# Scores of two steps in a row on TensorE in mixers A and C, then the fills and values of both, with C's bias matmuls ahead

## The chip, the cores and the metric

The kernel runs on all 8 cores of one Trainium2 chip. Cores 0 to 3 each take one of the four noisy samples, cores 4 to 7 four of the sixteen prompt sequences each; all run the same program, and nothing is exchanged between them. The metric is the device time of the slowest core, in microseconds (us), as a median over runs.

## The reference

One inference step of four layers. Each core has 1024 tokens of width 1024. In each layer three attention mixers read one projection of the normed input; their outputs are projected, gated, summed and added to the stream, and an MLP follows.

```python
for l in range(DEPTH):                                   # 4 layers
    h = rmsnorm(xs, g_norm1[l]) * (1.0 + ms[1]) + ms[0]
    qa, ka, va, qb, kb, vb, qc, kc, vc, gates = project(h, w_in[l], b_gate[l])
    oa = diff_attention(qa, [ka, cache_a_k], [va, cache_a_v], lam, ...)   # A: 8 heads of Q and K, 4 of V (128 wide)
    ob = gqa_attention(qb, [kb, cache_b_k], [vb, cache_b_v])              # B: 8 heads on 2 of K and V
    oc = neighbourhood_attention(qc, kc, vc, cache_c_k, cache_c_v, rel_bias[l])  # C: 8 heads, window of 8 rows
    xs = xs + ms[2] * merge(oa, ob, oc, gates, ...)
    xs = xs + ms[5] * sq_relu_mlp(rmsnorm(xs, g_norm2[l]) * (1.0 + ms[4]) + ms[3], w_ff1[l], w_ff2[l])

# C: the scores with the latent keys carry a learned relative bias, those with context keys don't
s_lat = einsum('brqhd,brkhd->bhrqk', qg, kg) * scale + bias
s_ctx = einsum('brqhd,bkhd->bhrqk', qg, k_ctx) * scale
p = softmax(concatenate([s_lat, s_ctx], axis=-1), axis=-1)
```

## The kernel before

Each layer has a head (projections of A), the attention stream, a merge, the output projection and the MLP. The stream is a list of 216 steps a layer, `STEPS`: 80 for A, 80 for B, 56 for C. A step is the scores of two heads (a tile of Q, one head on each half of the partitions) with keys, 512 columns a head. A unit is a tile of Q and a half of the queries: 10 steps in A and B, 7 in C. The first two steps of a unit are with the context keys. In C the other five are with latent keys and get the relative bias: for each head one matmul with an identity matrix and 512 columns (L708) opens the sum in PSUM, and the scores (L713) are added to it. The scores' matmuls use 64 rows of the array a head; all other matmuls use 128.

The order of TensorE's work in the stream is written out by hand in `pe_stream`. For each step n it issues the scores of n (`pe_scores`), then the fills that stand in a table for n, then the values of an earlier step. Fills are pieces of other work: projections for B and C (two matmuls of 512 columns each, L808 and L819), the rotation (L788) and square sums (L792) of B's heads, transposes of a finished unit (L798), and the modulation of the MLP and the next layer (sixteen one-column matmuls, L599). Values (L754, eight matmuls a step) follow the scores by three steps, and the first step of a unit by four, so in each unit one step has no values and the next has sixteen matmuls.

PSUM has 8 banks. Scores use banks 0 to 3: step n writes banks 2(n % 2) and 2(n % 2) + 1, so the scores of n wait until ScalarE has taken the exponential of n - 2:

```python
            if i >= 2:
                pe.wait_ge(EXP.sem, EXP.at(l, i - 2))
```

Values are summed in banks 4 to 6, and only once: the first values of a unit wait until VectorE has read the sums of the unit before (in A L1255 to L1263, then `wait_values_read`). Fills use banks 4 to 7.

ScalarE takes for each step one exponential of 1024 columns (L1019 without a bias column, L1022 with one) into a ring of six buffers. In A it also does the square (L1027), the logarithm (L1031) and the power (L1036) of the unit's norm, and for each of B's projected tiles a logarithm and a power (L1043, L1050). VectorE reads the values, copies each projected tile out of PSUM (for B four operations a tile, L1306 to L1312), sums the unit's squares (L1272), and in C multiplies the probabilities of the steps at the window's edge with row masks (L1227). Each engine works through its own program in the order of the steps. In the text, slot n is what stands in `pe_stream` between the scores of n and those of n + 1.

## Time and profile before

| | |
|---|---|
| median of 3 runs | 2905.79 us |
| lowest and highest run | 2903.8 and 3182.3 us |
| profiled execution | 2900.73 us, its slowest core spans 2899.7 us |
| spans of the cores | 2892.7 to 2899.7 us, mean granted clock of TensorE 0.995 to 0.997 |
| TensorE busy (core 1) | 2786.5 us, 96% |
| ScalarE busy | 1544.1 us, 53% |
| VectorE busy | 1328.7 us, 46% |

One execution is profiled on its slowest core. Times in the trace count from the first instruction. TensorE's matmuls are pipelined and their recorded ends overlap the next ones, so its busy share says little; the distance from one start to the next tells what a matmul costs. A timeline row joins like instructions that follow each other: start, length to the end of the last, engine, line, operation, what it writes and reads, and their number; in brackets the idle time ahead and what ended it.

### The profile page before, as it was taken

The numbers are of one execution on the slowest core, as the hardware profiler recorded it, in microseconds if no ns is written. First come the engines' busy times: TensorE is split into PE (matmuls) and PEld (weight loads), VectorE is DVE, ScalarE is ACT, GpSimd is POOL, SyncE is SP. The second block draws the span as 40 slices with busy tenths as digits, with TensorE's granted clock in tenths as the row PEclk, the third lists the DMA queues.
The fourth block names the chain that finished last, engine by engine and source line by source line (L and its number), as shares of the span: only waits on it lengthen the run. The fifth ranks groups of instructions, "written<-read, shape, count | busy, mean of one in ns | idle before, by whom it ended". The sixth has DMA issues, their size and how long they took to land.

```text
span 2899.7 us, 57689 instructions; the slowest of 8 cores (2892.7 to 2899.7 us)
## 1 busy us (share of the span) xinstructions
PE 2786.5 (96%) x21024; PEld 1367.4 (47%) x21024; DVE 1328.7 (46%) x2263; ACT 1544.1 (53%) x1971; POOL 146.1 (5%) x282
## 2 busy tenths in 40 slices
PE   3999999999999999999999999999999999999998
PEld 1455444444455544444445554444444555444443
DVE  1675444541367444453156635444216754445412
ACT  2698852531379973253058897234216988625311
POOL 0000000000000000000000000000001000000000
PEclk9999999999999999999999999999999999999999
DMA  9555354344374454433346516444334751243432
GB/s 192 121 111 102 70 88 84 73 80 79 70 150 82 92 99 72 91 73 74 73 99 124 103 57 109 77 76 81 74 72 110 126 105 48 51 80 73 87 73 73
DMA packets 80556, 259.09 MB, mean 89 GB/s; under 512 B 21408, under 2 KB 30752, under 8 KB 61344
## 3 DMA queue, kind: packets, MB, share of 16 engines
q0 software_dynamic: 50912, 207.18, 40.8%
q1 hardware_dynamic: 29376, 48.23, 4.7%
q8 instruction: 182, 2.98, 0.4%
q14 instruction: 86, 0.70, 0.1%
HBM read 420.59 MB, written 41.94 MB: 160 GB/s over the span
## 4 chain that ended last, share of the span: by engine, by line
PE 88%; DVE 4%; issue 3%; DMA 2%; ACT 2%; DVEq 0%; ACTq 0%; POOL 0%; SPq 0%; POOLq 0%
PE psall L892 15%; PE psall L905 15%; PE psall L838 11%; PE psall L754 9%; PE psall L713 8%; PE psall L808 7%; PE psall L848 6%; PE psall L876 4%; PE psall L819 2%; PE psall L645 2%; PE psall L708 2%; PE psall L599 1%; DMA wring<-w_mod 1%; DMA xT_s<-xT 1%; ACT pring L1019 1%
## 5 line engine op out<-in xcount | busy, mean ns | idle before, releaser
L1022 ACT ACTIVATE pring<-psall,sm_s 128x1024 bf16<-128x1024 f32 x480 | 524.5, 1119 | 90.9 <-PE psall L713 83.7
L905 PE MATMUL psall<-arena,wring 128*128 128x512 bf16 x2048 | 452.5, 379 | 0.0
L892 PE MATMUL psall<-hT_s,wring 128*128 128x512 bf16 x2048 | 444.0, 379 | 0.0
L1019 ACT ACTIVATE pring<-psall 128x1024 bf16<-128x1024 f32 x384 | 390.4, 1024 | 51.6 <-PE psall L713 46.6
L754 PEld LDWEIGHTS psall<-arena,pring 128*128 128x128 bf16 x6912 | 346.3, 98 | 143.7 <-issue 50.3
L754 PE MATMUL psall<-arena,pring 128*128 128x65 bf16 (+1 forms) x6912 | 407.5, 203 | 5.6 <-DVE raw L1263 2.7
L838 PE MATMUL psall<-hT_s,wring 128*128 128x512 bf16 x1536 | 362.8, 379 | 0.0
L713 PE MATMUL psall<-arena 64*128 64x256 bf16 (+1 forms) x2560 | 339.4, 314 | 12.8 <-ACT pring L1019 6.4
L941 ACT ACTIVATE sqb<-xT_s 128x512 bf16<-128x512 f32 x144 | 88.5, 625 | 488.8 <-DVE xT_s L1410 443.7
L1078 ACT ACTIVATE rf<-psall,sm_s 128x512 f32<-128x512 f32 x192 | 131.9, 687 | 356.8 <-PE psall L838 356.7
L892 PEld LDWEIGHTS psall<-hT_s,wring 128*128 128x128 bf16 x2048 | 200.4, 98 | 241.8 <-issue 1.2
L905 PEld LDWEIGHTS psall<-arena,wring 128*128 128x128 bf16 x2048 | 200.4, 98 | 241.6
L1425 DVE TENSOR_TENSOR arena<-rf 128x512 bf16<-128x512 f32 x256 | 177.0, 692 | 248.6 <-ACT rf L1096 248.6
L1096 ACT ACTIVATE rf<-psall 128x512 f32<-128x512 f32 x256 | 152.6, 596 | 259.5 <-PE psall L892 255.3
L1410 DVE SCALAR_TENSOR_TENSOR xT_s<-psall,mT,xT_s 128x512 f32<-128x512 f32 x128 | 95.7, 750 | 415.1 <-PE psall L905 368.3
L808 PE MATMUL psall<-hT_s,wring 128*128 128x512 bf16 x832 | 252.6, 385 | 5.7 <-DVE arena L1342 3.2
L838 PEld LDWEIGHTS psall<-hT_s,wring 128*128 128x128 bf16 x1536 | 149.6, 98 | 178.3
L848 PE MATMUL psall<-arena,wring 128*128 128x512 bf16 x768 | 197.2, 379 | 0.0
L713 PEld LDWEIGHTS psall<-arena 64*128 64x128 bf16 x2560 | 93.5, 93 | 166.7 <-issue 120.4
L1394 DVE TENSOR_TENSOR raw<-psall,rf 128x512 f32<-128x512 f32 x128 | 88.5, 692 | 150.9 <-PE psall L848 145.5
L645 PE MATMUL psall<-hT_s,wring 128*128 128x512 bf16 x512 | 120.6, 386 | 3.4 <-ACT hT_s L958 2.9
L876 PE MATMUL psall<-arena,wring 128*128 128x512 bf16 x512 | 119.6, 379 | 0.0
(108 smaller groups left out, 2336.0 us busy)
## 6 DMA issues: line engine op xcount, KB each, us to landing
wring<-w_ff POOLq DMA_DIRECT2D x64, 1024.0 KB, 8.5
wring<-w_mod POOLq DMA_DIRECT2D x48, 1024.0 KB, 13.6
wring<-w_gb POOLq DMA_DIRECT2D x48, 768.0 KB, 6.8
wring<-w_qkv POOLq DMA_DIRECT2D x28, 1024.0 KB, 9.1
nv<-stage SPq DMA_DIRECT2D x72, 256.0 KB, 2.4
nkT<-stage SPq DMA_DIRECT2D x72, 256.0 KB, 2.1
wring<-w_o POOLq DMA_DIRECT2D x8, 1024.0 KB, 8.5
nf<-rbx POOLq DMA_DIRECT2D x16, 448.0 KB, 14.0
```

The lines of the kernel that those rows point to most:

```text
L645: mm = pe.matmul(bank(name), wv[:, k, j * 128:(j + 1) * 128], hT[:, k, h * 512:(h + 1) * 512], start=k == 0, stop=k == 7)
L713: mm = pe.matmul(ps[:, 2 * (i % 2) + x, o:o + n], KT(mix, st.j, kt * 128, (kt + 1) * 128)[p, :], QT(mix, st.j, st.qp * 512 + q0, st.qp * 5 ...
L754: mm = pe.matmul(value_sums(mix, x, c), pring[:, i % NP, x, e:e + 128], V_and_one(mix, kt, st.j, x), start=st.first and opens, stop=st.las ...
L808: mm = pe.matmul(out, wv[:, k, j * 128:(j + 1) * 128], hT[:, k, h * 512:(h + 1) * 512], start=k == 0, stop=k == 7)
L838: i = pe.matmul(bank(("G", l, c, h, br)), gv[:, k, c % 2 * 128:(c % 2 + 1) * 128], hT[:, k, h * 512:(h + 1) * 512], start=k == 0, stop=k == 7)
L848: i = pe.matmul(bank(("B", l, c, h, br)), bv[:, k, c % 2 * 128:(c % 2 + 1) * 128], OT(br * 4 + k, h * 512, (h + 1) * 512), start=k == 0, s ...
L876: mm = pe.matmul(bank(("O", l, c, h)), wv[:, k, (c % 4) * 128:(c % 4 + 1) * 128], YT(k, h * 512, (h + 1) * 512), start=k == 0, stop=k == 7)
L892: mm = pe.matmul(bank(("F", l, j, h)), wv[:, k, j % 4 * 128:(j % 4 + 1) * 128], hT[:, k, h * 512:(h + 1) * 512], start=k == 0, stop=k == 7)
L905: mm = pe.matmul(bank(("E", l, c, h)), wv[:, j, :], arena[:, j * 1024 + h * 512:j * 1024 + (h + 1) * 512], start=j == 0, stop=j == 31)
L1019: act.activation(out=pring[:, i % NP, :, :], in_=ps[:, 2 * (i % 2):2 * (i % 2) + 2, :], func=AF.Exp, scale=0.125).then_inc(EXP.sem, EXP.do ...
L1022: act.activation(out=pring[:, i % NP, :, :], in_=ps[:, 2 * (i % 2):2 * (i % 2) + 2, :], func=AF.Exp, bias=smc("mb", st.col), scale=0.125). ...
L1425: dve.tensor_tensor(out=arena[:, j * 1024 + h * 512:j * 1024 + (h + 1) * 512], in0=rf[:, n % 4, :], in1=rf[:, n % 4, :], op=ALU.mult).then ...
```

## The change

`pe_scores` is split: `pe_scores_open` holds the waits and C's bias matmuls, `pe_scores` the scores themselves. `pe_stream` treats B's steps as before. For A and C it goes by pairs: with n even it issues the scores of n and n + 1, then fills and values of n, then fills and values of n + 1. Where both steps of a pair in C have a bias (16 pairs a layer), both bias groups come first, then both scores. No instruction is added or left out, and the other engines' programs are unchanged.

```diff
--- before.py
+++ after.py
@@ -172,6 +172,13 @@
 
 STEPS = attention_steps("A") + attention_steps("B") + attention_steps("C")
 NA, NB, NC = 80, 80, 56
+
+
+def biased(i):
+
+    return STEPS[i].mix == "C" and STEPS[i].parts[0][0] < 8
+
+
 NS = len(STEPS)
 LAG = 3
 
@@ -674,7 +681,7 @@
                     pe_rotate(pe, l, turned)
                     turned += 1
 
-        def pe_scores(pe, l, i):
+        def pe_scores_open(pe, l, i):
 
             st = STEPS[i]
             mix = st.mix
@@ -696,8 +703,7 @@
                     pe.wait_ge(KRD.sem, KRD.at("P", l, "C", "k", st.j, 1))
                 if st.g == 0:
                     pe.wait_ge(s_ck[MIXES.index(mix)], 16 * (l + 1))
-            cbias = mix == "C" and st.parts[0][0] < 8
-            if cbias:
+            if mix == "C" and st.parts[0][0] < 8:
                 if st.qp == 0 and STEPS[i - 1].parts[0][0] == 9:
                     pe.wait_ge(s_rb[st.j % 2], 16 * (2 * l + st.j // 2 + 1))
                 k1, q0, _, _ = st.parts[0]
@@ -706,6 +712,12 @@
                     t = ECt(2 * st.j + x, u0, u0 + 128)
                     b = bass.AP(t.tensor, t.offset, [list(t.ap[0]), [128, 2], [1, 256]])
                     pe.matmul(ps[:, 2 * (i % 2) + x, :], identb[:, :], b, start=True, stop=False)
+
+        def pe_scores(pe, l, i):
+
+            st = STEPS[i]
+            mix = st.mix
+            cbias = mix == "C" and st.parts[0][0] < 8
             for kt, q0, n, o in st.parts:
                 stop = not cbias or o + n == 512
                 for x in range(2):
@@ -822,7 +834,18 @@
 
         def pe_stream(pe, l):
             for n in range(NS):
-                pe_scores(pe, l, n)
+                if STEPS[n].mix == "B":
+                    pe_scores_open(pe, l, n)
+                    pe_scores(pe, l, n)
+                elif n % 2 == 0 and biased(n) and biased(n + 1):
+                    pe_scores_open(pe, l, n)
+                    pe_scores_open(pe, l, n + 1)
+                    pe_scores(pe, l, n)
+                    pe_scores(pe, l, n + 1)
+                elif n % 2 == 0:
+                    for i in (n, n + 1):
+                        pe_scores_open(pe, l, i)
+                        pe_scores(pe, l, i)
                 for f in FILLS[l][n]:
                     pe_fill(pe, l, f)
                 if VALUES[n]:
```

On TensorE, in mixer A, the steps 2 to 5 of a steady unit. Before (L713 scores, L808 projection, L754 values):

```order
L713 MATMUL psall<-arena 128x512 x2
L808 MATMUL psall<-hT_s,wring 128x512 x2
L754 MATMUL psall<-arena,pring 128x129 x8
L713 MATMUL psall<-arena 128x512 x2
L808 MATMUL psall<-hT_s,wring 128x512 x2
L713 MATMUL psall<-arena 128x512 x2
L808 MATMUL psall<-hT_s,wring 128x512 x2
L754 MATMUL psall<-arena,pring 128x129 x16
L713 MATMUL psall<-arena 128x512 x2
L808 MATMUL psall<-hT_s,wring 128x512 x2
L754 MATMUL psall<-arena,pring 128x129 x8
```

The same work after the change, where the lines are L725, L820 and L766:

```order
L725 MATMUL psall<-arena 128x512 x4
L820 MATMUL psall<-hT_s,wring 128x512 x2
L766 MATMUL psall<-arena,pring 128x129 x8
L820 MATMUL psall<-hT_s,wring 128x512 x2
L725 MATMUL psall<-arena 128x512 x4
L820 MATMUL psall<-hT_s,wring 128x512 x2
L766 MATMUL psall<-arena,pring 128x129 x16
L820 MATMUL psall<-hT_s,wring 128x512 x2
L766 MATMUL psall<-arena,pring 128x129 x8
```

The scores of steps 3 and 5 moved ahead of the fills and values of steps 2 and 4; between the last values of one unit (the x8 behind the first projection) and the first of the next (x16) one group of scores stands where two stood.

On TensorE, in mixer C, steps 30 to 33 of a layer, with what each matmul waits for. Before (L708 bias, L713 scores, L754 values; exp_done is the exponential's count):

```order
L708 MATMUL psall<-nf,identb 128x512 [waits exp_done,ld_rb0]
L708 MATMUL psall<-nf,identb 128x512
L713 MATMUL psall<-arena 128x256 x4
L754 MATMUL psall<-arena,pring 128x65 [waits exp_done]
L754 MATMUL psall<-arena,pring 128x65 x7
L708 MATMUL psall<-nf,identb 128x512 [waits exp_done]
L708 MATMUL psall<-nf,identb 128x512
L713 MATMUL psall<-arena 128x256 x4
L708 MATMUL psall<-nf,identb 128x512 [waits exp_done]
L708 MATMUL psall<-nf,identb 128x512
L713 MATMUL psall<-arena 128x256 x4
```

After, the same stretch (L714 bias, L725 scores, L766 values):

```order
L714 MATMUL psall<-nf,identb 128x512 [waits exp_done,ld_rb0]
L714 MATMUL psall<-nf,identb 128x512
L714 MATMUL psall<-nf,identb 128x512 [waits exp_done]
L714 MATMUL psall<-nf,identb 128x512
L725 MATMUL psall<-arena 128x256 x8
L766 MATMUL psall<-arena,pring 128x65 [waits exp_done]
L766 MATMUL psall<-arena,pring 128x65 x7
L714 MATMUL psall<-nf,identb 128x512 [waits exp_done]
L714 MATMUL psall<-nf,identb 128x512
L714 MATMUL psall<-nf,identb 128x512 [waits exp_done]
L714 MATMUL psall<-nf,identb 128x512
L725 MATMUL psall<-arena 128x256 x8
```

The second bias group of a pair, which waits for the exponential of the step just before the pair, moved ahead of the first step's scores.

## Rows read from the trace of the kernel before

**Rows 1.** The chain that ended last (section 4 of the page), by engine.

```profile
PE 88%; DVE 4%; issue 3%; DMA 2%; ACT 2%; DVEq 0%; ACTq 0%; POOL 0%; SPq 0%; POOLq 0%
```

**Rows 2.** Busy time by stretch: four units of A; C dense; C light, layers 1, 3.

```profile
core 1: us, PE busy (x) PEld busy (x) DVE busy (x) ACT busy (x) POOL busy (x), PEclk, DMA share, GB/s
863.24:914.07 50.83, 49.56 (x619) 30.43 (x616) 36.77 (x76) 47.20 (x61) 2.12 (x4) 1.00 0.49 92
1022.90:1064.05 41.15, 40.36 (x451) 19.12 (x450) 22.04 (x39) 29.75 (x28) 2.11 (x4) 1.00 0.47 86
1064.05:1099.00 34.95, 32.35 (x495) 16.81 (x491) 16.17 (x34) 29.10 (x29) 2.64 (x5) 1.00 0.75 130
2472.74:2505.80 33.06, 29.71 (x383) 14.08 (x380) 16.22 (x29) 28.91 (x29) 1.59 (x3) 1.00 0.36 63
```

**Rows 3.** TensorE in order of time, mixer A, layer 1 (start us, us, engine, line, operation).

```profile
878.11 0.61 PE L754 MATMUL psall<-arena,pring 128*128 128x129 bf16 x8
...
880.62 1.07 PE L754 MATMUL psall<-arena,pring 128*128 128x129 bf16 x16
881.62 0.39 PE L713 MATMUL psall<-arena 64*128 64x512 bf16 x2
881.94 0.60 PE L808 MATMUL psall<-hT_s,wring 128*128 128x512 bf16 x2
882.38 0.62 PE L754 MATMUL psall<-arena,pring 128*128 128x129 bf16 x8
882.93 0.39 PE L713 MATMUL psall<-arena 64*128 64x256 bf16 x4
```

**Rows 4.** ScalarE in order of time, the same unit, same columns.

```profile
883.70 1.01 ACT L1019 ACTIVATE pring<-psall 128x1024 bf16<-128x1024 f32 x1
884.60 1.11 ACT L1022 ACTIVATE pring<-psall,sm_s 128x1024 bf16<-128x1024 f32 x1
885.89 0.30 ACT L1031 ACTIVATE ss<-ss,epsl 128x4 f32<-128x4 f32 x1 [0.17 <-DVE ss L1272]
886.09 1.09 ACT L1022 ACTIVATE pring<-psall,sm_s 128x1024 bf16<-128x1024 f32 x1
...
890.08 1.04 ACT L1019 ACTIVATE pring<-psall 128x1024 bf16<-128x1024 f32 x1
```

**Rows 5.** VectorE in order of time, the same unit.

```profile
880.05 0.42 DVE L1263 TENSOR_TENSOR raw<-psall,rr 128x256 f32<-128x256 f32 x1
...
882.65 0.69 DVE L1306 COPY rf<-psall 128x512 f32<-128x512 f32 x1 [1.32 <-PE psall L808]
...
885.12 0.68 DVE L1272 TENSOR_REDUCE ss<-rs 128x4 f32<-128x512 f32 x1
```

**Rows 6.** TensorE in order of time, mixer C, layer 1, light part.

```profile
1066.24 0.59 PE L708 MATMUL psall<-nf,identb 128*128 128x512 bf16 x2 [0.24 <-ACT pring L1019]
1066.77 0.39 PE L713 MATMUL psall<-arena 64*128 64x256 bf16 x4
1067.09 0.42 PE L754 MATMUL psall<-arena,pring 128*128 128x65 bf16 x8
...
1068.49 0.59 PE L708 MATMUL psall<-nf,identb 128*128 128x512 bf16 x2 [0.21 <-ACT pring L1019]
```

**Rows 7.** ScalarE in order of time, the same place.

```profile
1067.32 1.02 ACT L1019 ACTIVATE pring<-psall 128x1024 bf16<-128x1024 f32 x1 [0.41 <-PE psall L713]
1068.43 2.25 ACT L1022 ACTIVATE pring<-psall,sm_s 128x1024 bf16<-128x1024 f32 x2
1070.92 1.02 ACT L1019 ACTIVATE pring<-psall 128x1024 bf16<-128x1024 f32 x1 [0.24 <-PE psall L713]
```

**Rows 8.** Busy time and granted clock in two stretches of layer 0 (columns as in 2).

```profile
230.00:234.00 4.00, 3.04 (x48) 1.65 (x48) 3.90 (x8) 3.91 (x7) 0.00 (x0) 1.00 0.01 4
234.00:238.00 4.00, 3.82 (x40) 2.15 (x40) 1.09 (x5) 2.04 (x3) 0.53 (x1) 0.57 0.17 66
```

## The prediction, made before the changed kernel was run

> **What bounds the kernel now.** I read the chain that ended last first [rows 1]: TensorE holds 88% of it, so a stage costs what its TensorE program costs, unless another engine is nearly as long there. Then the stretches of the attention stream [rows 2], where the change acts. Steps are numbered from 0 within a mixer; a pair is (n, n+1) with n even; exp(n) is ScalarE's exponential of step n. Mixer A repeats in units of 10 steps; four steady units of layer 1 last 50.83 us, 12.71 each, with ScalarE busy 47.20 of the 50.83. In mixer C the first 28 steps of a layer (41.15 us) carry projection fills in nearly every step and TensorE is dense; the last 28 steps carry few and take 34.95 us in layer 1 and 33.06 us in layer 3. So A is nearly balanced between two engines, and in both mixers it matters when an exponential can start, not only how much TensorE has to do.
>
> Four durations carry the sum, read as distances between starts, since the recorded ends of matmuls overlap:
> - A change between full matmuls and the half-row matmuls of the scores costs 0.10 us each way. Into scores: eight value matmuls to the next scores are 0.55 us, sixteen are 1.00, so eight are 0.45 [rows 3]. Out of scores: 0.32 us to a fill, where one 512-column matmul lasts 0.22 [rows 3]. The same into scores in C: bias to scores 0.53 for two matmuls of 0.22 [rows 6].
> - Scores start to their exponential start, when ScalarE is free: 0.55 us [rows 6, 7].
> - End of an exponential to the first matmul that waits for it: 0.15 us (1068.34 to 1068.49) [rows 6, 7].
> - Exponentials in a row start 0.90 us apart after one without a bias column [rows 4] and about 1.0 after one with it; the last one of a row lasts 1.02 or 1.11 to its end [rows 4, 7].
>
> **The switches saved.** A merged pair enters and leaves the scores once where it did so twice: 0.20 us of TensorE's time. In A all 40 pairs of a layer merge, in C 24 of 28 (in the pair of steps 8 and 9 of each 14 a bias stands between the scores, and nothing merges). TensorE's own saving is 40 x 4 x 0.20 = 32 us in A and 24 x 4 x 0.20 = 19 us in C, 51 in all. The TensorEngine Tiling page of the Trainium skill (Tiling Modes, Key Properties) says that a change of tiling mode drains TensorE; the 0.10 us rows agree with it. By that rule alone the kernel would gain the 51 us. By the rows of the waits it doesn't, as follows.
>
> **The wait that moves.** Scores of step n+1 write the two banks that exp(n-1) reads. Before, fills and values of step n stood between scores n and scores n+1 and covered that exponential. Now the wait stands directly behind step n, and fills and values of both steps, and the next pair's scores, are queued behind it.
>
> **C, pairs of two biased steps.** There are 16 a layer. The bias matmul of step n+1 is what waits for exp(n-1), and it now stands ahead of scores n. So nothing of the new pair can reach ScalarE until exp(n-1) has ended, and ScalarE stands still meanwhile. The loop from the end of exp(n-1) to the end of exp(n+1): wake 0.15, second bias up to scores n 0.53, scores to exponential 0.55, two exponentials 0.90 + 1.11 (or 1.0 + 1.02): 3.24 us [rows 4, 6, 7]. TensorE's work of such a pair without projections is 2 x 0.43 of bias + 0.10 + 2 x 0.22 of scores + 0.10 + 2 x 0.25 of values, about 2.0, and with projections in both steps 2.9, so the loop ends last in both.
> - Light part (28 steps): of 14 steps four pairs take 3.24, 12.96. The pair of two context steps takes two exponentials in a row, 1.8. In steps 8 and 9 only exp(9) starts late, 0.15 + 0.53 + 0.55 + 1.11 = 2.34 from the end of exp(7). In steps 6 and 7 the bias of step 6 waits for exp(4), which ends 0.9 ahead of exp(5), so exp(6) comes 1.23 - 0.9 = 0.33 late: 0.33 + 1.0 + 1.02 = 2.35. Together 19.5, twice 39.0. Against 34.95 in layer 1 (layers 0 and 2 are like it) and 33.06 in layer 3 [rows 2]: 3 x 4.05 + 5.9 = +18 us.
> - Dense part: eight pairs at 3.24 to 3.4 where TensorE's own 3.1 held before, +2; the three other kinds of pair lose their second switch and go down to ScalarE's pace, -1.5. Net +0.5 a layer, +2 us.
> C together: +20 us. Lower bound +12, if the dense part keeps 2 us more a layer of its saved switches (24 x 0.20 = 4.8 a layer are saved in all of C); upper bound +26, if VectorE's masks and reads, which now come bunched, add 1.5 a layer.
>
> **A.** Only scores n+1 wait; scores n go ahead of it, so ScalarE has an exponential to start at once. But TensorE stands at the pair's second scores, and all fills and values come after. One unit then closes over this chain: exp(1) ends, 0.15 to scores 3, 0.32 to the projection, 0.44 to the values of slot 2, which are the last of the unit before. VectorE reads their sums, and the next unit's first values start 2.51 us after those began (878.11 to 880.62, with the read ending at 880.47) [rows 3, 5]; before, two scores with a switch each lay in that time beside two projections, now one switch less does. Sixteen value matmuls 0.90, then the projection of slot 5; from its start to ScalarE's small logarithm of the row sums are 3.95 us (881.94 to 885.89), since VectorE makes its four operations on that projection ahead of the sum [rows 3 to 5]. Then 0.20 to exp(8) and 5.03 to the end of exp(11) [rows 4]. Sum 0.15 + 0.32 + 0.44 + 2.51 + 0.90 + 3.95 + 0.20 + 5.03 = 13.50 against 12.71: +0.79. Over 7 of 8 units (the first is bound by two whole value projections) and 4 layers: +22 us.
> If the two VectorE terms don't end last, the chain runs over scores 4 to 6: 0.15 + 0.32 + 1.33 + 0.10 + 0.22 + 0.32 + 2.23 + 0.10 + 0.55 = 5.32 to exp(6), and 7.42 to the end of exp(11) (883.70 to 891.12) [rows 4]: 12.74, no change. So A lies between 0 and +22; below nothing by at most the 0.2 that ScalarE spends waiting for VectorE in a unit, -6. I take +22, since both VectorE stretches are read at these very places and neither gets shorter by the new order; the range reaches down to 0.
>
> Costed at nothing: mixer B, whose order stays (its first steps start from the same state, at most 1 us a layer); SP's and GpSimd's queues, which wait for nothing that moves by more than a pair (the next relative biases are fetched 17 steps before use); ScalarE's, VectorE's, SP's and GpSimd's own programs, which keep their order.
>
> **Sum.** 20 + 22 = +42 us on the profiled execution's 2900.7, 2943. The median of the runs is 5.1 above that execution: 2905.8 + 42 = **2948 us**.
>
> **Rivals.**
> 1. A is neutral, C as above (A's VectorE terms hidden). For it: TensorE's waits in A are short today, and 12.74 is the sum without them. Against: the 2.51 is already followed by values with no slack. +20: 2926.
> 2. The saving goes through (the other side): ScalarE keeps its buffers full, TensorE gives back its 51 us: 2855. It needs exp(n-1) to have ended when the bias of n+1 comes up, that is a pair of over 3.24 us of TensorE work; only the longest dense pairs of C come near. ScalarE at 47.20 of 50.83 in A leaves at most 0.9 a unit, 29 us in all, to gain there.
> 3. Slower by over 2%, one mechanism: in C's light part TensorE would stand about a third of the time, and its clock falls. The trace has this once in layer 0: after a stretch with 3.04 of 4.00 us busy and a wait for VectorE, the next 4 us show a granted clock of 0.57, so 1.2 GHz for most of them [rows 8]. Against: the light part today, with its waits, shows 1.00 [rows 2]. Price: some 28 us of TensorE's work in each light part would take 56 where 39 are there, +17 a layer, +68 for four: 3017 with every stretch slow. It decides, beyond 2%, from a quarter of them on; with half of them slow it gives 2983.
>
> **Chances.** Forecast 0.60 (its own range 2931 to 2965), rival 1 0.25, rival 2 0.06, rival 3 0.09. Rival 2 is left out of the range, and most of rival 3: 2917 to 2966. A change of under 2% (58 us) is about what a measurement of this kernel can't tell from none. Faster by over 2% needs more than the whole saving: 0.02. Slower by over 2%: rival 3 and the forecast's upper end, 0.14. Within: 0.84.
>
> **What would show it.** Right: in C's light part the two bias groups of a pair split by a wait for an exponential of 0.5 to 1 us, exponentials coming in twos with a pause of 1.2 us (0.15 + 0.53 + 0.55) ahead of each two, 28 steps in about 39 us in every layer alike; in A a unit of 13.2 to 13.6 us, with waits of TensorE for the read of the values about 0.5 longer than now; scores of two steps 0.22 apart; B unchanged. Wrong: a light part of under 37 us would mean that the bias wait is covered after all; a unit of 12.7 or less in A that the VectorE terms don't bind; a granted clock below 0.95 in C is rival 3.

## The result, and the profile after

| | before | after |
|---|---|---|
| median | 2904.88 us (4 runs) | 2965.47 us (4 runs: 2948.62, 2948.96, 2981.97, 3233.41) |
| ratio | | 1.0191 [1.016, 1.0222] |
| TensorE's share of the chain that ended last | 88% [rows 1] | 75% |
| idle time ahead of the exponentials, both lines | 90.9 + 51.6 = 142.5 us | 96.8 + 87.9 = 184.7 us |

The change makes the kernel slower by 1.6 to 2.2%; by the two lowest executions alone it would be 1.5%. In some executions, here in those of 2981.97 and 3233.41 us, the cores of one die show a lower granted clock and longer spans than those of the other (in the first, cores 0 to 3 with 0.976 to 0.986); all ratios leave out the executions that this lengthened most, here 3233.41. What follows reads core 7 of the execution of 2981.97 us, whose clock is 0.996 and whose span is 2945.4 us, where core 7 of before spans 2898.1. The two lowest executions, 2948.62 and 2948.96, are 44 us above the median of before; the forecast was +42, to 2948.

The chain and the dearest groups of the page after (its slowest core; columns: busy, mean ns of one, idle time ahead and what ended most of it). TensorE's work is the same, but the chain now goes through ScalarE (11%) and through stretches that wait for nothing the profile shows (7%):

```profile
PE 75%; ACT 11%; issue 7%; DVE 4%; DMA 2%; ACTq 0%; DVEq 0%; POOL 0%; SPq 0%; POOLq 0%
...
L1045 ACT ACTIVATE pring<-psall,sm_s 128x1024 bf16<-128x1024 f32 x480 | 522.9, 1116 | 96.8 <-PE psall L725 90.6
...
L1042 ACT ACTIVATE pring<-psall 128x1024 bf16<-128x1024 f32 x384 | 389.9, 1024 | 87.9 <-PE psall L725 84.0
...
L725 PE MATMUL psall<-arena 64*128 64x256 bf16 (+1 forms) x2560 | 317.5, 313 | 60.1 <-ACT pring L1042 35.3
...
L714 PE MATMUL psall<-nf,identb 128*128 128x512 bf16 x320 | 92.2, 377 | 32.6 <-ACT pring L1042 15.8
```

The same two lines of ScalarE in the kernel before:

```profile
L1022 ACT ACTIVATE pring<-psall,sm_s 128x1024 bf16<-128x1024 f32 x480 | 524.5, 1119 | 90.9 <-PE psall L713 83.7
L1019 ACT ACTIVATE pring<-psall 128x1024 bf16<-128x1024 f32 x384 | 390.4, 1024 | 51.6 <-PE psall L713 46.6
```

TensorE waits 60.1 us ahead of scores (L725) and 32.6 us ahead of biases (L714), most of both for exponentials. ScalarE is idle for 184.7 us ahead of its exponentials, 174.6 of them for scores (130.3 before); on core 7 the waits for scores are 173.6 and 125.7 us. Each waits for the other in turn, more than before: a loop through both engines.

Busy time by stretch, core 7 after: four units of A in layer 1; C's dense part; C's light part of layers 1 and 3 (the same stretches as [rows 2]):

```profile
core 7: us, PE busy (x) PEld busy (x) DVE busy (x) ACT busy (x) POOL busy (x), PEclk, DMA share, GB/s
874.81:928.77 53.96, 47.35 (x619) 30.78 (x617) 36.40 (x76) 47.60 (x62) 2.12 (x4) 1.00 0.43 81
1039.60:1081.15 41.55, 39.20 (x449) 19.90 (x448) 22.09 (x39) 28.31 (x28) 2.11 (x4) 1.00 0.51 86
1081.15:1120.69 39.54, 32.14 (x497) 17.65 (x493) 16.74 (x34) 28.36 (x29) 2.64 (x5) 1.00 0.73 113
2511.74:2550.88 39.14, 29.61 (x376) 14.92 (x376) 16.35 (x29) 28.18 (x30) 1.19 (x3) 1.00 0.31 54
```

A's four units went from 50.83 to 53.96 us (12.71 to 13.49 a unit), C's light part from 34.95 and 33.06 to 39.54 and 39.14, all at a granted clock of 1.00, the level of 2.4 GHz. From the starts of the exponentials of one core, in both kernels core 7, layers 0 to 3:

| stretch | before | after | sum of differences |
|---|---|---|---|
| A, step 0 to 79 | 102.2, 102.3, 102.2, 103.4 | 105.8, 107.6, 108.0, 107.8 | +19.0 |
| B | 97.05, 97.09, 97.20, 96.96 | 96.97, 98.65, 97.05, 97.21 | +1.6 |
| C dense | 41.13, 41.06, 41.07, 40.66 | 41.55, 41.55, 41.63, 41.55 | +2.4 |
| C light | 34.71, 34.40, 34.45, 33.11 | 39.37, 39.54, 39.65, 39.14 | +21.0 |

B's 1.6 is layer 1 alone, where the granted clock of this core fell for a moment (0.83 in the stretch 950 to 960 us; core 5 of the same execution, where it did not, has 97.36 there). The rest, about 3 us, lies between the layers' streams. Core 7 of before has the longest A of layer 0 of its eight cores; between the means of all cores before and of cores 4 to 7 after, the differences are +20.3 for A, -0.2 for B, +2.3 for C dense and +20.4 for C light.

C's light part, TensorE and then ScalarE, two rows of pairs (the place of [rows 6, 7]):

```profile
1083.55 1.28 PE L714 MATMUL psall<-nf,identb 128*128 128x512 bf16 x4
1084.76 0.61 PE L725 MATMUL psall<-arena 64*128 64x256 bf16 x8
1085.30 0.42 PE L766 MATMUL psall<-arena,pring 128*128 128x65 bf16 x8
1086.48 0.59 PE L714 MATMUL psall<-nf,identb 128*128 128x512 bf16 x2 [0.75 <-ACT pring L1042]
1087.48 0.59 PE L714 MATMUL psall<-nf,identb 128*128 128x512 bf16 x2 [0.41 <-ACT pring L1045]
1088.01 0.61 PE L725 MATMUL psall<-arena 64*128 64x256 bf16 x8
```

```profile
1085.31 1.02 ACT L1042 ACTIVATE pring<-psall 128x1024 bf16<-128x1024 f32 x1 [1.22 <-PE psall L725]
1086.23 1.11 ACT L1045 ACTIVATE pring<-psall,sm_s 128x1024 bf16<-128x1024 f32 x1
1088.56 1.11 ACT L1045 ACTIVATE pring<-psall,sm_s 128x1024 bf16<-128x1024 f32 x1 [1.22 <-PE psall L725]
1089.57 1.01 ACT L1042 ACTIVATE pring<-psall 128x1024 bf16<-128x1024 f32 x1
```

Read the loop off it: the second exponential ends at 1087.34; the second bias goes at 1087.48 (0.14), the scores at 1088.01 (0.53), the next exponential at 1088.56 (0.55), and its pair ends at 1090.58. That is 3.24 us, with ScalarE idle for 1.22 of it. TensorE idles too, for 0.75 us ahead of the first biases (1086.48), which wait for the exponential before, and for 0.41 ahead of the second.

A, the unit's end and the next one's start, TensorE, ScalarE and VectorE (the place of [rows 3 to 5]):

```profile
890.90 0.39 PE L725 MATMUL psall<-arena 64*128 64x512 bf16 x2 [0.57 <-ACT pring L1042]
891.23 0.60 PE L820 MATMUL psall<-hT_s,wring 128*128 128x512 bf16 x2
891.67 0.62 PE L766 MATMUL psall<-arena,pring 128*128 128x129 bf16 x8
...
894.17 1.07 PE L766 MATMUL psall<-arena,pring 128*128 128x129 bf16 x16 [0.33 <-DVE raw L1286]
895.08 0.59 PE L820 MATMUL psall<-hT_s,wring 128*128 128x512 bf16 x2
```

```profile
885.73 1.10 ACT L1045 ACTIVATE pring<-psall,sm_s 128x1024 bf16<-128x1024 f32 x1
...
889.72 1.04 ACT L1042 ACTIVATE pring<-psall 128x1024 bf16<-128x1024 f32 x1
...
896.61 1.02 ACT L1042 ACTIVATE pring<-psall 128x1024 bf16<-128x1024 f32 x1 [0.78 <-PE psall L725]
...
899.02 0.30 ACT L1054 ACTIVATE ss<-ss,epsl 128x4 f32<-128x4 f32 x1 [0.38 <-DVE ss L1295]
```

```profile
893.62 0.41 DVE L1286 TENSOR_TENSOR raw<-psall,rr 128x256 f32<-128x256 f32 x1
...
895.78 0.69 DVE L1329 COPY rf<-psall 128x512 f32<-128x512 f32 x1 [0.90 <-PE psall L820]
...
898.25 0.68 DVE L1295 TENSOR_REDUCE ss<-rs 128x4 f32<-128x512 f32 x1
```

The exponential ends at 890.76, and from there 0.14 to the scores, 0.33 to the projection, 0.44 to the last values of the old unit, 2.50 to the first values of the new one (behind VectorE's read, which ends at 894.03), 0.91 to the next projection, 3.94 to the logarithm (behind VectorE's four operations on that projection and the sum), 0.20 to the exponential and 5.03 (885.73 to 890.76) to the end that closes the loop: 13.49 us.

### The profile page after: what moved, and what is told of

Same layout as the page of the kernel before. It is cut to its first block, busy times and chain, and to the rows that moved or that the text cites. A ratio compares the mean times of both kernels' runs of the same rounds, so it can differ in the third digit from the quotient of the medians.

```text
span 2980.9 us, 57360 instructions; the slowest of 8 cores (2935.3 to 2980.9 us)
## 1 busy us (share of the span) xinstructions
PE 2759.6 (93%) x20695; PEld 1384.8 (46%) x21024; DVE 1328.6 (45%) x2263; ACT 1537.3 (52%) x1971; POOL 146.1 (5%) x282
## 4 chain that ended last, share of the span: by engine, by line
PE 75%; ACT 11%; issue 7%; DVE 4%; DMA 2%; ACTq 0%; DVEq 0%; POOL 0%; SPq 0%; POOLq 0%
PE psall L928 16%; PE psall L915 15%; PE psall L861 11%; ACT pring L1045 6%; PE psall L766 6%; PE psall L871 6%; PE psall L725 5%; ACT pring L1042 4%; PE psall L820 4%; PE psall L899 4%; PE psall L652 3%; PE psall L714 2%; DMA wring<-w_mod 1%; PE psall L831 1%; DMA xT_s<-xT 1%
## 5 line engine op out<-in xcount | busy, mean ns | idle before, releaser
L1045 ACT ACTIVATE pring<-psall,sm_s 128x1024 bf16<-128x1024 f32 x480 | 522.9, 1116 | 96.8 <-PE psall L725 90.6
L928 PE MATMUL psall<-arena,wring 128*128 128x512 bf16 x2012 | 473.0, 393 | 2.2
L915 PE MATMUL psall<-hT_s,wring 128*128 128x512 bf16 x2004 | 451.2, 385 | 2.5
L1042 ACT ACTIVATE pring<-psall 128x1024 bf16<-128x1024 f32 x384 | 389.9, 1024 | 87.9 <-PE psall L725 84.0
L766 PE MATMUL psall<-arena,pring 128*128 128x65 bf16 (+1 forms) x6912 | 400.6, 203 | 16.6 <-DVE raw L1286 9.5
L766 PEld LDWEIGHTS psall<-arena,pring 128*128 128x128 bf16 x6912 | 344.5, 97 | 141.0 <-issue 45.6
L725 PE MATMUL psall<-arena 64*128 64x256 bf16 (+1 forms) x2560 | 317.5, 313 | 60.1 <-ACT pring L1042 35.3
L861 PE MATMUL psall<-hT_s,wring 128*128 128x512 bf16 x1500 | 359.0, 379 | 4.0 <-ACT pring L1045 2.4
L820 PE MATMUL psall<-hT_s,wring 128*128 128x512 bf16 x732 | 227.9, 384 | 17.3 <-issue 11.7
L725 PEld LDWEIGHTS psall<-arena 64*128 64x128 bf16 x2560 | 103.6, 93 | 202.9 <-issue 166.3
L871 PE MATMUL psall<-arena,wring 128*128 128x512 bf16 x752 | 194.9, 379 | 0.8
L652 PE MATMUL psall<-hT_s,wring 128*128 128x512 bf16 x500 | 120.2, 389 | 4.3 <-ACT hT_s L981 2.9
L714 PE MATMUL psall<-nf,identb 128*128 128x512 bf16 x320 | 92.2, 377 | 32.6 <-ACT pring L1042 15.8
```

The lines of the kernel that those rows point to most:

```text
L652: mm = pe.matmul(bank(name), wv[:, k, j * 128:(j + 1) * 128], hT[:, k, h * 512:(h + 1) * 512], start=k == 0, stop=k == 7)
L725: mm = pe.matmul(ps[:, 2 * (i % 2) + x, o:o + n], KT(mix, st.j, kt * 128, (kt + 1) * 128)[p, :], QT(mix, st.j, st.qp * 512 + q0, st.qp * 5 ...
L766: mm = pe.matmul(value_sums(mix, x, c), pring[:, i % NP, x, e:e + 128], V_and_one(mix, kt, st.j, x), start=st.first and opens, stop=st.las ...
L820: mm = pe.matmul(out, wv[:, k, j * 128:(j + 1) * 128], hT[:, k, h * 512:(h + 1) * 512], start=k == 0, stop=k == 7)
L861: i = pe.matmul(bank(("G", l, c, h, br)), gv[:, k, c % 2 * 128:(c % 2 + 1) * 128], hT[:, k, h * 512:(h + 1) * 512], start=k == 0, stop=k == 7)
L871: i = pe.matmul(bank(("B", l, c, h, br)), bv[:, k, c % 2 * 128:(c % 2 + 1) * 128], OT(br * 4 + k, h * 512, (h + 1) * 512), start=k == 0, s ...
```

## The experiments

Medians are over all executions; ratios are to the kernel before on the same chip. Stage times are from the starts of the exponentials.

**Each mixer alone.** Two kernels, with `pe_stream` in the old order for one of the two:

```diff
-                if STEPS[n].mix == "B":
+                if STEPS[n].mix != "A":      # e1; and != "C" for e2
                     pe_scores_open(pe, l, n)
                     pe_scores(pe, l, n)
```

> The changed kernel, but mixer C in its old order; only A goes by pairs. My theory (the second scores of a pair wait uncovered for the exponential ahead, and A's unit then closes over two stretches of VectorE): A's units stay at 13.5 us against 12.7, so 19 to 22 us slower than the kernel before, some 2925. Rival (A keeps its saved switches and C carries the whole loss): 2875 to 2905, units of 12 us. C's light part back at 33 to 35 us.

> The changed kernel, but mixer A in its old order; only C goes by pairs, bias groups first. My theory (a loop of 3.24 us for each pair of biased steps): light part 39.4 us, dense part 41.5, together 23 us slower than before, some 2928. Rival (A carries the loss): 2885 to 2905. The two losses should add up to that of the whole change, 44; if they come to much less or more, the mixers act on one another.

A alone: 2921.83 us, ratio 1.0073 [1.0056, 1.0089], which is +21 us; units of 13.49 and C back at 41.1 and 34.1 to 34.4. C alone: 1.0086 [1.0066, 1.0106], +25 us (the two lowest of four runs are 2924.58 and 2926.49); units of 12.7, C at 41.6 and 39.4. The two parts, 21 and 25, add up to the whole within the intervals, and each mixer's stage times are those that it has in the whole change: they don't act on each other.

**C's biases not ahead of the scores.** The pairs stay, but the second bias stands behind the first step's scores:

```diff
-                elif n % 2 == 0 and biased(n) and biased(n + 1):
-                    pe_scores_open(pe, l, n)
-                    pe_scores_open(pe, l, n + 1)
-                    pe_scores(pe, l, n)
-                    pe_scores(pe, l, n + 1)
```

> The changed kernel, but in C the bias matmuls of step n+1 stand behind the scores of n, ahead of its own scores; the pairs are kept, and no switch is saved where both steps have a bias. My theory (what costs in C is that the wait for the exponential of n-1 stands ahead of scores n, so that ScalarE has nothing to start): a pair of biased steps falls from 3.24 to about 2.35 where no fills bind it, the light part to 33 to 35 us, the dense part to 39 to 41; in all 20 to 25 us faster than the changed kernel, about 2926. Rival (the pairing costs in C too, wherever the bias stands): light part at 37 or more, 2940 or more. Second rival (saved switches carry C): slower than the changed kernel, since 16 pairs a layer lose 0.2 us each, +13.

The two lowest of six runs are 2918.01 and 2918.43, ratio 1.0061 [1.004, 1.0081]: 31 us less than after, more than the 20 to 25 expected. C's dense part takes 39.5 in all four layers, 1.2 to 1.6 less than before the change. The light part takes 34.5 to 36.6 on cores 0 to 3 in layers 0 to 2 (as means 35.0, 35.4 and 35.3, where 34.8, 34.4 and 34.7 stood), and 32.9 in layer 3. So the order of the biases costs more than all of C's loss: with only that undone, C is some 4 us faster than before the change by its stages (5.9 less in the dense part, 1.6 more in the light part), and this kernel is 3.4 us faster than the one with A alone in pairs, 2918.2 against 2921.6, though their intervals overlap.

**The second bias last.** The same pairs, but the second step's bias closes its sum instead of opening it, so that both scores stand together and what waits for the exponential is the shortest piece. A is in the old order:

```diff
+                elif n % 2 == 0:
+                    pe_scores_open(pe, l, n)
+                    pe_scores(pe, l, n)
+                    pe_scores_open(pe, l, n + 1, True)   # waits only
+                    pe_scores(pe, l, n + 1, True)        # scores open the sum, bias adds to it
```

> A in its old order. In C pairs as in the changed kernel, but the bias of the pair's first step opens its sum as before, and the bias of the second step is added behind its scores, so one entry and one exit of the scores serve all 28 pairs, and scores n wait for nothing of exp(n-1). My theory (the loss in C is the place of the bias, the saving of switches is real where TensorE is dense): dense part 37 to 39 us against 41.1, light part 33 to 35, in all 4 to 12 us faster than the kernel before, 2893 to 2901. Rival (a pair in C always loses as much as it saves): within 2 us of before or slower. Second rival (a wait moves to VectorE's masks and reads): light part over 36.

2900.07 us in 13 runs, ratio 0.9981 [0.9971, 0.999]: faster than before, by some 5.5 us (4 to 12 were expected). Stretches of one core (C dense, C light in layer 1, C light in layer 0):

```profile
1013.40:1051.29 37.89, 37.24 (x432) 19.82 (x431) 21.58 (x39) 28.40 (x28) 2.11 (x4) 1.00 0.41 91
1051.29:1085.35 34.06, 31.09 (x502) 17.88 (x499) 16.56 (x33) 28.69 (x29) 2.64 (x5) 1.00 0.83 137
348.16:384.05 35.89, 31.33 (x503) 17.94 (x500) 16.65 (x33) 28.70 (x30) 2.64 (x5) 1.00 0.79 131
```

The dense part went from 41.1 to 37.9, 3.2 us a layer (2.8 in layer 3, from 40.7), with TensorE busy for 37.24 of it. A dense pair in TensorE's order of time:

```profile
1016.27 0.59 PE L721 MATMUL psall<-nf,identb 128*128 128x512 bf16 x2
1016.80 0.61 PE L734 MATMUL psall<-arena 64*128 64x256 bf16 x8
1017.34 0.60 PE L721 MATMUL psall<-nf,identb 128*128 128x512 bf16 x2
1017.78 0.59 PE L832 MATMUL psall<-hT_s,wring 128*128 128x512 bf16 x2
1018.21 0.41 PE L778 MATMUL psall<-arena,pring 128*128 128x65 bf16 x8
1018.46 0.59 PE L832 MATMUL psall<-hT_s,wring 128*128 128x512 bf16 x2
1018.89 0.59 PE L721 MATMUL psall<-nf,identb 128*128 128x512 bf16 x2
```

No wait is left in it: 0.53 into the scores, 0.54 through both and out, 0.44, 0.43, 0.25, 0.43. Into the scores, through both steps and out is 0.53 + 0.54 + 0.44 = 1.51 us, where two single steps cost 2 x (0.53 + 0.32) = 1.70 [rows 3, 6]: 0.19 saved, one switch in and one out. Here the saving of the switches is real. Over 14 pairs it is 2.8 us of the 3.2. With the second bias behind the first scores only 4 of 14 pairs save a switch, 0.8 us, and the dense part was 1.6 shorter; so 0.4 to 0.8 us of the gains in the dense part are something else, which no run separates.

The light part keeps 34.1 only at best, and 33 to 35 were expected; in layers 0 and 2 it takes 34.5 to 37.8 over the eight cores (before 34.2 to 35.3).

**VectorE's part in A.** Four kernels take one or both of the VectorE stretches out of the chain, with the pairs of A and C left as in the changed kernel. Either the sum of squares goes ahead of the four operations on the projected tile, or between its second and third (then the call stands in the function that makes the four operations):

```diff
-                    if n == e + 4:
+                    if n == e + 3:      # e4: ahead of the tile; e8, e9: moved inside it, behind its second operation
                         dve_unit_sums(dve, l, g)
```

or TensorE issues both fills of the unit's two boundary steps ahead of all their values, so that the read of the values is covered:

```diff
+                if STEPS[n].mix == "A" and n % 10 in (4, 5):    # e6, e9
+                    if n % 10 == 4:
+                        for f in FILLS[l][n] + FILLS[l][n + 1]:
+                            pe_fill(pe, l, f)
+                        for i in (n, n + 1):
+                            if VALUES[i]:
+                                pe_values(pe, l, VALUES[i])
+                    continue
```

> The changed kernel, but VectorE sums a unit's squares one slot earlier, ahead of its four operations on the projected tile of slot 5. Tests the second VectorE term in A. My theory (from the projection of slot 5 over VectorE's four operations and the sum to ScalarE's logarithm, 3.95 us, is on the loop): the unit falls from 13.49 to about 13.0, 31 units, 15 us faster than the changed kernel. Rival (TensorE's waits alone set the unit): no change, 13.5.

> The changed kernel, but in A, in the pair of slots 4 and 5 of each unit, both projections come ahead of the values of both slots. The first values of a unit get 0.44 us more room behind VectorE's read, and the projection reaches VectorE 0.9 us earlier; ScalarE's and the scores' waits stay. My theory (both VectorE stretches together make A's loss): the unit falls from 13.49 to 12.5 to 12.8 us, 20 to 28 us faster than the changed kernel, some 2926. Rival (the uncovered wait of the second scores makes A's loss): the unit stays above 13.2.

> The changed kernel, but VectorE sums a unit's squares between the second and the third of its four operations on the projected tile. The run with the sums ahead of all four showed ScalarE's wait for the sums gone and the rotation on TensorE waiting 0.73 us for the tile instead, so the unit didn't fall. Here the rotation isn't delayed. Theory (two VectorE paths run nearly level, one through the rotation and one through the sums, and only shortening both helps): the unit falls to 12.9 to 13.1, 12 to 18 us faster than the changed kernel. Rival (neither path binds): 13.5.

> The changed kernel with both edits of A: projections ahead of the values in slots 4 and 5, and the sum of squares between the second and third operation on the tile. If the first edit already takes both VectorE terms off the loop, the second adds nothing: unit 12.5 to 12.8, the same as with the first alone within 3 us. If the sums still bind there, it is 0.2 or more a unit faster than the first alone.

| kernel | median | ratio | unit of A |
|---|---|---|---|
| before | | | 12.70 |
| after | 2965.47 | 1.0191 [1.016, 1.0222] | 13.49 |
| sums ahead of the tile | 2951.64 | 1.0176 [1.0161, 1.0191] | 13.56 |
| sums between | 2937.12 | 1.0113 [1.0099, 1.0128] | 13.00 |
| fills first | 2927.41 | 1.0101 [1.0071, 1.013] | 12.57 |
| sums between and fills first | 2926.95 | 1.0079 [1.0065, 1.0093] | 12.57 |

The first missed: 15 us faster than the changed kernel were expected, and with 2950.57 to 2953.15 us against the 2948.62 and 2948.96 of after it gained nothing. TensorE, ScalarE and VectorE in that kernel, core 7, in order of time:

```profile
884.11 0.69 DVE L1295 TENSOR_REDUCE ss<-rs 128x4 f32<-128x512 f32 x1 [1.05 <-ACT rs L1050]
884.72 0.68 DVE L1329 COPY rf<-psall 128x512 f32<-128x512 f32 x1
...
886.14 0.38 PE L800 MATMUL psall<-tmpb,permb 128*128 128x512 bf16 x1 [0.73 <-DVE tmpb L1331]
...
886.70 0.30 ACT L1054 ACTIVATE ss<-ss,epsl 128x4 f32<-128x4 f32 x1
...
887.45 1.11 ACT L1045 ACTIVATE pring<-psall,sm_s 128x1024 bf16<-128x1024 f32 x1 [0.45 <-PE psall L725]
```

The logarithm no longer waits for the sum, but the tile's first operations stand behind it, and the rotation's matmul (L800) waits 0.73 us for them with the scores of the next pair queued behind it on TensorE; the exponential then waits 0.45 for scores instead. Behind the sum's path lay the rotation's, of nearly the same length. With the sum placed between, neither waits for the other, and the unit falls to 13.00. With the fills first TensorE no longer waits for the read of the values, and the logarithm no longer for the sum, since the projection comes earlier: 12.57, below the 12.70 of before, and the other edit adds nothing to it. This edit takes away both waits at once, so it doesn't say how much each of them cost.

**Putting them together, and the light part's pause.** Three kernels: the second bias last in C's dense part alone (the light part in the old order), with A old; all of C with the second bias last and A in pairs with the fills first; and A so with C's dense part alone:

```diff
-                if STEPS[n].mix != "C":
+                if STEPS[n].mix != "C" or n >= 188:
```

> The version with the second step's bias last, but only in C's dense part (28 steps); the light part and mixers A and B issue step by step as before the change. If the dense part's gain stands alone: dense 37.9 us and light 34.4 in layers 0 to 2, 33.1 in layer 3, so 4 x 3.1 = 12 us less than before the change in C, about 2893. If the light part's own loss in that version (34 to 37.8 us) came from what the shorter dense part hands to it, light stays near 36 to 37.8 and the time near 2900.

> All of C in twos with the second bias last, and A in twos with both fills ahead of both values at the unit's two steps that carry the values. The parts measured alone give A's unit 12.57 us against 12.70, 28 units, so 3 to 4 us less than the version with C's part alone: about 2896 to 2897. If A's part is worth nothing beside C's: 2900.

> A as in the version with both fills first, C in twos with the second bias last in the dense part alone, the light part step by step. Both gains together: about 2889 to 2893. If neither the light part nor A's part gives its share: 2900.

| kernel | median | ratio |
|---|---|---|
| dense part alone | 2901.46 | 0.9982 [0.9972, 0.9993] |
| all of C, and A | 2898.44 | 0.9982 [0.9967, 0.9997] |
| dense part alone, and A | 2896.60 | 0.9984 [0.9956, 1.0012] |

All three are within their intervals of the version with C's part alone (0.9981); none gave the 10 us that the sum of the parts promised (2893, 2896 to 2897 and 2889 to 2893 us were expected). The dense part has its 37.9 in each, A's units 12.57 where A is changed, but the light part takes 34.7 to 38.0 in layers 0 to 2 of the first kernel although its order is that of before. The kernel with all of C in pairs left open whether the light part's own order costs this; here it is something that the shorter dense part hands on. The loss sits at one or two places a layer. TensorE in layer 0 of that kernel, core 4:

```profile
356.87 0.39 PE L734 MATMUL psall<-arena 64*128 64x256 bf16 x4
357.20 0.27 PE L778 MATMUL psall<-arena,pring 128*128 128x65 bf16 x3
359.27 0.67 PE L778 MATMUL psall<-arena,pring 128*128 128x65 bf16 x13 [1.81 <-issue]
```

TensorE stops between the third and the fourth of sixteen value matmuls, where no wait stands in the program. What moved over DMA from 356.5 to 357.8 on that core, by queue, kind, packets, MB and share:

```profile
q0 software_dynamic: 25, 0.20, 104.0%
q8 instruction: 1, 0.02, 5.5%
```

A packet on the instruction queue ends at 357.75, and TensorE goes on 1.5 us later. In the kernel before, the packet for that place started 3.3 us after the exponential of C's step 27, ended 1.07 us ahead of the sixteen matmuls (at 365.35 on core 7), and TensorE ran through them; here it started at 5.0.

```profile
366.42 0.98 PE L754 MATMUL psall<-arena,pring 128*128 128x65 bf16 x16
```

I read the same place (5.6 to 5.9 us after that exponential) in layers 0 and 2 on all eight cores, in the kernel before and in the five whose dense part is short, 96 places:

| | places | packet ended, us after that exponential | TensorE went on after the packet's end |
|---|---|---|---|
| pause of 0.9 to 2.3 us | 71 (none of before) | 5.0 to 6.7 | 0.9 to 1.6 us |
| no such pause | 25 (all 16 of before) | 3.4 to 5.2 | |

The pause also keeps its place in the program: in layer 0 it comes behind the 3185th matmul of the core, in layer 2 behind the 13687th, in all 71 places (the 3138th and the 13476th on cores whose trace misses some records). In the two kernels with the light part in pairs that is between the seventh and the eighth of eight scores, in the three others between the third and the fourth of the values. So the pause goes with a place in the stream of instructions and with a late packet, and not with what the instructions do. My reading is that the faster dense part brings TensorE to the end of the instructions that it has. That the packet is what it waits for is argued and not shown, since no run moved the packet alone. As a mean over the cores, the light part of the first kernel takes 36.9, 35.3 and 36.6 us in layers 0, 1 and 2, where 34.8, 34.4 and 34.7 stood: it gives back 2.1, 0.8 and 1.9 us of the 3.2 that the dense part saved.

The pause isn't all of it. Three stretches of the same core, the pause in the first two (columns as in [rows 2]):

```profile
355.00:358.00 3.00, 2.25 (x25) 0.81 (x23) 0.95 (x3) 2.72 (x3) 0.00 (x0) 1.00 1.00 150
358.00:361.00 3.00, 1.73 (x19) 0.75 (x19) 1.29 (x2) 0.54 (x1) 0.00 (x0) 0.77 0.98 156
361.00:364.00 3.00, 3.00 (x48) 1.86 (x44) 0.69 (x1) 1.17 (x2) 0.00 (x0) 0.67 0.99 181
```

Behind the pause the granted clock falls to 0.77 and 0.67, that is to 1.2 GHz for part of both stretches, and the two bias matmuls that followed each other into the scores in 0.53 us take 0.98 (359.75 to 360.73). In the first kernel this happened in 6 of the 24 light parts of layers 0 to 2. In layers 0 and 2 these take 37.7 to 38.0 us, the others, whose clock stays at 1.00, 35.7 to 37.0. No light part of the kernel before shows it, nor one of the changed kernel on cores 4 to 7.

Why the packet comes late was tried once. The first three gate weight loads of each layer were cut to an eighth:

```diff
+            if kind == "g" and b[2] == 0:
+                n = 384
+                src = src[:, 0:n]
```

> The version with the second step's bias last in C's dense part alone, and in each layer the first three gate weight loads, which start during C's light part, bring 96 KB instead of 768 KB each, so most of those weights are left out and the output is wrong by it. There the light part of layers 0 and 2 lost 3 us at one place: TensorE stood 1.8 us inside the values of step 192 with nothing in the trace that it waited for, and a packet of its instruction queue had ended 1.5 us before it went on. If that packet came late because the transfers of weights fill the 16 DMA engines (share 0.99 there), the place goes down to about 0.3 us and the light part to about 34.4 us in layers 0 to 2 (33.1 in layer 3): about 2889 us, 6 to 10 less than that version. If the pause belongs to the shorter dense part itself, or to the order of issue, light stays at 35 to 38 us in layers 0 to 2 and the time near 2897 to 2901.

2894.92 us, ratio 0.9983 [0.9955, 1.0012], and the light part as in the kernel that it changes: 34.5 to 38.0 in layer 0. But the DMA engines' share was 0.95 to 1.09 up to the pause all the same, because another 1 MB of modulation weights and the 448 KB of biases moved there; it fell to 0.01 only behind it. The edit didn't empty the engines where the packet was late, so it speaks for neither theory. In layer 3, where no modulation weights are loaded for a next layer, the light part takes 33.0 to 33.1 on all cores and shows no pause. That fits crowded DMA engines, but the cause of the late packet stays open.

## Why the prediction was right or wrong

**The sign and the mechanism were right**, and the size: 2948 against 2948.6 and 2949.0 in the two lowest runs. The median of all four, 2965.5, is at the upper end of the range (2917 to 2966), moved there by the two longer executions. That 2948 comes so near is in part luck: C lost about 3 us more than forecast, A 2 to 3 less, and about 3 lie between the streams, which the sum had at nothing. The terms:

- *C, pairs of two biased steps.* 3.24 forecast; 3.24 to 3.25 in each of the eight such pairs of layer 1's light part, built of the same four terms (0.14, 0.53, 0.55, 2.02 where 0.15, 0.53, 0.55, 2.01 stood). The other pairs took 1.93, 2.45 and 2.33 where 1.8, 2.35 and 2.34 stood. The light part: 39.0 forecast, 39.1 to 39.7 measured, alike in all layers; +18 forecast, +21.0 measured. Half of this miss is that two of the small pairs were sized 0.1 short each; the other half is that 34.95, read on core 1, was taken for layers 0 to 2, where core 7 has 34.71, 34.40 and 34.45.
- *C, dense part.* +0.5 a layer forecast; +0.4 to +0.9 measured.
- *A.* 13.50 a unit forecast, 13.49 measured, term by term within 0.01 us. +22 forecast, +19.0 measured on core 7 and +20.3 as a mean: the units of before weren't all 12.71 (in layer 1 the third took 12.94, in layer 3 the fourth 13.68), so they lost less. This term was mis-sized by taking four steady units for all 28.
- *B* kept its time, 96.97 to 97.36 in three layers of core 7 and in all four of core 5. *The clock* was 1.00 in both light parts shown, so rival 3 did not come about in the changed kernel. What it describes, a stop of TensorE in C's light part and then a fall to 1.2 GHz, did come in the kernels with a shorter dense part.
- *Two of the smaller signs missed.* The wait between the two bias groups of a pair was to be 0.5 to 1 us and is 0.41 where shown and nowhere longer in that light part; the longer one, 0.75, stands ahead of the first group. TensorE's wait for the read of the values was to grow by 0.5 us a unit; it is 0.33 in the unit shown, and before it was 0.3 or less and absent from most units, while the distance that the sum uses, from the last values to the next unit's first, came out as forecast, 2.50 us.
- *The switches* (0.20 us a pair) are real. The Trainium skill's page TensorEngine Tiling (Tiling Modes, Key Properties) says that a change of tiling mode drains TensorE; the dense pair above, with both scores in 0.54 us from first start to the next matmul, and 3.2 us a layer saved in C's dense part, agree with it. Each pair there saves one pass in and out, 14 pairs x 0.20 = 2.8 us of the 3.2.

**What the experiments add or correct.**

- The prediction's sum of a unit named one chain. It was the one that ended last, but not alone: a path through the rotation was level with the one through the sum. Forecasting what an edit of that chain brings would have failed on it, as the expectation for the sums ahead did.
- It put the floor of A without VectorE's terms at 12.74, "no change". A steady unit goes down to 12.57 once the values' read is covered, but the first unit of a layer stays longer (14.49 against 14.0 to 14.1 in layers 1 to 3), and over all of A the means of the eight cores give 409.2 us before and 408.3 and 406.4 in the two last kernels with A in pairs: 1 to 3 us less. Rival 1's "A is neutral" was right for that case, and only there.
- It held C's loss for a matter of the pairs. It is one of where the second bias stands: ahead of the scores +25, behind the first scores about -3, last of all -5.5. Rival 2's condition (a pair of over 3.24 us of TensorE work) was tied to the bias ahead; with the bias last a dense pair of 2.62 us runs without any wait.

## What to carry to other kernels

When steps are merged so that one switch of TensorE serves two, ask of every instruction in the merged group what it waits for, and put the one with the latest wait last: here the same pairs cost 25 us or gain 5 by the place of two matmuls a pair. Then write the loop from the end of the awaited work back to itself, engine by engine, from rows of the present trace; where it is longer than TensorE's own work for the same steps, it sets the pace, and the length of the steady loops was right to 0.01 us. Before editing the term that ends last, look for a second path of the same length, and count the unsteady units too. And measure what a gain in one stretch does to the next: of the 3 us a layer saved in C's dense part, 1 to 2 were lost again in the light part.

## What the runs showed of the hardware

- Into and out of the half-row matmuls TensorE loses 0.10 us each (0.53 against 0.43, 0.32 against 0.22), also where eight of them stand together (0.54 where eight of 256 columns at 0.055 are 0.44): the pair costs one way in and one out.
- TensorE can stop in the middle of a group of matmuls with no wait in the program, up to 2.3 us. At the place read, all 71 such stops came behind the same matmul of the program, whatever matmul stood there, and ended 0.9 to 1.6 us after a 16 KB packet on the instruction queue. That the packet is the cause is not shown.
- Behind such a stop the granted clock fell in some of the light parts (0.77 and 0.67 in the two stretches shown, 1.00 ahead of them), and in layers 0 and 2 of the first combined kernel these took 37.7 to 38.0 us against 35.7 to 37.0.
